# The values' transposes and the first logits one product later on TensorE, the first output unit between the two halves of the first probabilities

## The diff under test

Only TensorE's order changes. `value_windows` and `logits(0)` each stand behind one more piece of P3, the last piece of P4 stands ahead of `probs_T(0, 0)`, and `out_unit(0, 0)` stands between `probs_T(0, 0)` and `probs_T(0, 1)`, so that `logits(1)`, `values(0)` and `ya_totals(0)` come after it. The other engines' streams are as before.

```diff
             in_product("P3", 0)
+            in_product("P3", 1)
             value_windows(0)
             value_windows(1)
-            in_product("P3", 1)
+            in_product("P3", 2)
             value_windows(2)
             value_windows(3)
-            in_product("P3", 2)
+            in_product("P3", 3)
             logits(0)
-            in_product("P3", 3)
-            for i in IN_ORDER["P4"][:3]:
+            for i in IN_ORDER["P4"]:
                 in_product("P4", i)
             probs_T(0, 0)
-            in_product("P4", IN_ORDER["P4"][3])
-            probs_T(0, 1)
-            logits(1)
-            values(0)
-            ya_totals(0)
...
             out_unit(0, 0)
+            probs_T(0, 1)
+            logits(1)
+            values(0)
+            ya_totals(0)
             out_unit(0, 1)
             out_unit(1, 0)
             probs_T(1, 0)
```

## The program it belongs to

```python
h = rms_norm(x, mix_norm_g[l])
proj = h @ w_in[l]
u_a, v_a, q, k, v = jnp.split(proj, splits, axis=-1)
y_a = spatial_gating(u_a, v_a, sgu_ln_g[l], sgu_ln_b[l], sgu_w[l], sgu_b[l])
y_b = window_sink_attention(q..., k..., v..., sinks[l], rel_bias)   # window 128, per-head sinks
y_a = rms_norm(y_a, group_norm_g[l, :D_A])
y_b = rms_norm(y_b, group_norm_g[l, D_A:])
x = x + jnp.concatenate([y_a, y_b], axis=-1) @ w_out[l]
h = rms_norm(x, ffn_norm_g[l])
x = x + (jax.nn.silu(h @ w_gate[l]) * (h @ w_up[l])) @ w_down[l]
return rms_norm(x, final_norm_g)
```

## Where the time went without the edit

| what | value |
|---|---|
| device time, median of 3 (range) | 933.28 us (931.42 to 933.52) |
| the profiled execution: device time | 932.85 us |
| the profiled execution: span | 931.0 us |
| TensorE (PE) busy, share of the span | 913.9 us, 98% |
| VectorE (DVE) busy | 582.9 us, 63% |
| ScalarE (ACT) busy | 431.1 us, 46% |
| GpSimd (POOL) busy | 404.2 us, 43% |
| TensorE's share of the chain that ended last | 90% |

### One profiled run, no edit

One profiled execution on the slowest core, in us unless ns is written; L12 is line 12 of the kernel. 1 busy time (PEld: TensorE's weight loads), 2 busy tenths in 40 slices (PEclk: granted clock), 3 DMA queues, 4 the chain that ended last, 5 costly groups with the idle time before them and its releaser, 6 DMA issues.

```text
span 931.0 us, 11952 instructions
## 1 busy us (share of the span) xinstructions
PE 913.9 (98%) x4229; PEld 749.8 (81%) x4229; DVE 582.9 (63%) x772; ACT 431.1 (46%) x837; POOL 404.2 (43%) x396
## 2 busy tenths in 40 slices
PE   9999998899999999999999999999999999999996
PEld 7888886678778878888888888888888888888885
DVE  5659889876667966464553644636446676544763
ACT  6657546865655733333333324333334354443451
POOL 1459582522224287575675665845754000000031
PEclk9999999999999999999999999999999999999999
DMA  9797344312233343726437255273457996656642
GB/s 329 244 260 216 107 119 137 91 46 91 69 105 122 102 152 119 226 85 209 154 107 246 84 190 178 95 237 115 156 186 266 345 391 192 201 186 199 187 150 115
DMA packets 151487, 158.56 MB, mean 170 GB/s; under 512 B 27576, under 2 KB 109060, under 8 KB 151428
## 3 DMA queue, kind: packets, MB, share of 16 engines
q1 hardware_dynamic: 150756, 157.40, 52.6%
q10 hardware_dynamic: 672, 0.40, 0.1%
HBM read 117.26 MB, written 40.50 MB: 169 GB/s over the span
## 4 chain that ended last, share of the span: by engine, by line
PE 90%; DVE 3%; issue 3%; POOL 1%; ACT 1%; DMA 1%; DVEq 0%; POOLq 0%; SPq 0%; ACTq 0%
PE ps L862 28%; PE ps L864 28%; PE ps L863 28%; PE ps L1030 1%; PE ps L1053 1%; PE ps L978 1%; PE ps L1042 1%; PE ps L1125 1%; DVE P_lo L2107 1%; DMA A22s<-in_w_gate 1%; DMA wB_raw<-in_w_in 0%; PE ps L886 0%; POOL V L721 0%; DVE T_lo L2094 0%; ACT S L1478 0%
## 5 line engine op out<-in xcount | busy, mean ns | idle before, releaser
L2107 DVE TENSOR_TENSOR P_lo<-P_raw,P_hi 128x512 fp32r<-128x512 f32 x132 | 114.8, 884 | 86.3 <-ACT P_hi L1570 79.0
L862 PE MATMUL ps<-T_hi,P_hi 128*128 128x512 f32 x352 | 137.1, 389 | 0.0
L863 PE MATMUL ps<-T_lo,P_hi 128*128 128x512 f32 x352 | 136.9, 389 | 0.0
L864 PE MATMUL ps<-T_hi,P_lo 128*128 128x512 f32 x352 | 136.9, 389 | 0.0
L806 POOL TENSOR_TENSOR wd<-wd 128x256 f32<-128x256 f32 x88 | 80.6, 916 | 93.7 <-DMA wd<-in_w_down 88.6
L862 PE MATMUL ps<-rb_hi,ra_hi 128*128 128x512 f32 x308 | 119.8, 389 | 0.0
L863 PE MATMUL ps<-rb_lo,ra_hi 128*128 128x512 f32 x308 | 119.8, 389 | 0.0
L864 PE MATMUL ps<-rb_hi,ra_lo 128*128 128x512 f32 x308 | 119.8, 389 | 0.0
L1681 ACT ACTIVATE ra_hi<-ra 128x512 fp32r<-128x512 f32 x77 | 48.6, 632 | 98.4 <-DMA rb<-w_down_T 59.5
L654 POOL TENSOR_SCALAR late<-late 128x1 f32<-128x1 f32 x12 | 5.2, 434 | 193.3 <-ACT junk L1749 177.1
L2201 DVE TENSOR_TENSOR ra_lo<-ra,ra_hi 128x512 fp32r<-128x512 f32 x77 | 55.4, 719 | 37.7 <-ACT ra_hi L1681 37.3
(11 more groups left out here) (274 smaller groups left out, 2033.3 us busy)
## 6 DMA issues: line engine op xcount, KB each, us to landing
wd<-in_w_down SPq DMA_DIRECT2D x44, 256.0 KB, 3.3
w_down_T<-wd SPq DMA_DIRECT2D x22, 512.0 KB, 4.6
ra<-act_S SPq DMA_DIRECT2D x44, 256.0 KB, 2.7
rb<-w_down_T SPq DMA_DIRECT2D x44, 256.0 KB, 3.0
act_S<-Q SPq DMA_DIRECT2D x33, 256.0 KB, 3.7
ra<-act_A SPq DMA_DIRECT2D x33, 256.0 KB, 4.8
rb<-in_w_down SPq DMA_DIRECT2D x33, 256.0 KB, 5.5
P_raw<-in_w_gate SPq DMA_DIRECT2D x22, 256.0 KB, 3.7
```

What stands on the lines that cost most here:

```text
L862: mm(dst, lhs[0], rhs[0], start=start, stop=False, skip_group_check=onto)
L863: mm(dst, lhs[0], rhs[1], start=False, stop=False, skip_group_check=onto)
L864: return mm(dst, lhs[1], rhs[0], start=False, stop=stop, skip_group_check=onto)
L2107: tt(w_l[p, m][:], src[:], w_h[p, m][:].bitcast(F32), ALU.subtract).then_inc(w_split, 1)
```

## On the chip

About level: a run takes 0.4% more time than it did.

The changed kernel takes 936.16 us (median of 5 runs, 935.64 to 937.31) against 933.28 us before: a ratio of 1.004, 95% interval 1.0025 to 1.0055. It is slower by 2.9 us. In the profiled executions the span goes from 931.0 to 934.3 us, 3.3 us more, while TensorE's busy time goes only from 913.9 to 914.7 us.

The account below looks back on a forecast made before the run. TensorE was taken to bound the kernel almost everywhere, waiting for other engines in this stretch. The second tile's transpose moving from 182.14 to about 183.5 us, plus 1.7 us at half clock, gave about +3.1 us: 936.4 us, range 933.2 to 939.5.

Parts of the forecast that it names:

- the output unit's delay: First output unit ahead of the totals' transposes: totals' reduction at 173.9 us against 172.5, second tile's transpose at about 183.5.
- VectorE's steps ahead of it: Before the first output unit: VectorE's chain starts no earlier, and the low rows of y_a are finished at 167.94 us.
- the low clock: Behind the wait for the second tile's probabilities, some 4 us idle: TensorE falls to half clock, 1.7 us more.
- What sets the end: Second tile's probabilities: their transpose waits for VectorE's normalization, tied by its fixed order to the totals' transposes at 171.81 us.
- The step that failed: At the first logits: they still need ScalarE's value copies at about 149.5 us, so VectorE's chain starts no earlier.
- other side: Strongest way to a faster result: the clock holds, VectorE's and ScalarE's steps run a little earlier; about 934.0 us.
- The second fall of the clock: Ahead of the first output unit: a possible further fall of TensorE's clock, adding another 1.7 us.
- No slack behind: Behind the second tile's probabilities: TensorE's stream has no slack to take back the loss of about 3.1 us.

## Afterwards

### Why the prediction was right

**The main cause.** The first output unit now runs ahead of the transposes of y_a's totals on TensorE, and VectorE, in its fixed order, starts the second row tile's softmax only behind them. TensorE's wait for that tile's probabilities grows from 1.48 to 4.19 us: TensorE is done with the work ahead of it 1.94 us sooner (178.72 against 180.66 us), and the probabilities come 0.77 us later (182.91 against 182.14 us). Behind that wait TensorE runs at half clock (granted 0.50). In the profiled executions the later probabilities make 0.77 us and the clock 2.53 us (the work from there to the third tile's transposes took 15.09 us instead of 12.56): together the 3.30 us by which the span grew. With both of the changed kernel's waits filled with unused matmuls, the clock stayed at 1.00 in the profiled execution and the median was 933.98 us, against 936.16 with the change as it is and 933.28 before it (933.40 in the runs beside the filled kernel).

**The time and the direction.** 936.4 us was forecast and 936.16 measured. That the two lie so close is luck. Three terms of the sum were off and nearly cancelled: the output unit's delay was 1.75 us and not 1.4, VectorE's steps ahead of it ran 0.96 us sooner and not as before, and the low clock cost 2.53 us and not 1.7.

**What sets the end.** The prediction said that the second tile's probabilities wait for VectorE, and VectorE, in its fixed order, for the transposes of the totals. That held: with those four transposes alone moved behind the unit, the kernel before took 938.66 us instead of 933.22, and the probabilities came 2.78 us later, counted from VectorE's first normalization. Of the rest of the loss in its profile, 1.33 us lie ahead of that normalization, where the clock stayed low longer, and 1.56 us behind the probabilities.

**The size of the delay.** The sum from the low rows of y_a, the last input that the output unit waits for, to the reduction of the totals was 5.9 us (unit 2.7, transposes 0.5, logits 1.1, values 1.0, totals 0.6; from 167.9 it gives 173.8, where the prediction wrote 173.9). The trace has 6.31 us, from 166.97 to 173.28. Before, that way took 4.56 us (167.94 to 172.50). So the output unit in its new place costs the second tile 1.75 us (6.31 less 4.56), against 1.4 forecast. It costs less than its own 2.7 us because TensorE no longer waits 1.12 us ahead of the values.

**The step that failed.** The prediction held that the wait removed ahead of the first logits brings nothing on VectorE: "VectorE's chain starts no earlier", because the first logits still wait for ScalarE's copies. The logits did start at the same time (149.67 against 149.63 us), but VectorE's chain behind them ran 0.96 us ahead. It hung on two more things. One is the last piece of P3, which used to run behind the logits, in part at half clock, and ended at 155.34 us. The other is VectorE's subtraction just ahead of the add of that piece, which took 1.72 us and ended at 155.24; in the changed kernel it took 0.69. As the two ended within 0.1 us, taking away one alone would have brought at most some 0.2 us (an estimate from these ends); the change took away both. TensorE's last matmul of P3 in the kernel before, VectorE's timeline there, then VectorE's of the changed kernel:

```profile
154.94 0.40 PE L864 MATMUL ps<-hT_hi,wB_lo 128*128 128x512 f32 x1
```

```profile
153.52 1.72 DVE L1859 TENSOR_TENSOR wB_lo<-wB_raw,wB_hi 128x512 fp32r<-128x512 f32 x1
155.37 0.69 DVE L1882 TENSOR_TENSOR U<-ps,U 128x512 f32<-128x512 f32 x1
...
163.32 1.23 DVE L2019 TENSOR_TENSOR S<-S,small 128x1024 f32<-128x1024 f32 x1
```

```profile
153.44 0.69 DVE L1858 TENSOR_TENSOR wB_lo<-wB_raw,wB_hi 128x512 fp32r<-128x512 f32 x1
154.05 0.68 DVE L1881 TENSOR_TENSOR U<-ps,U 128x512 f32<-128x512 f32 x1
154.65 1.17 DVE L1858 TENSOR_TENSOR w_lo<-w_raw,wB_hi 128x512 fp32r<-128x512 f32 x1
```

The add of P3's last piece (`U<-ps,U`) comes at 154.05 us instead of 155.37. Before, ScalarE also idled 2.31 us for the same piece, ahead of splitting the last weights of P4 at 155.43 us; now it splits them at 153.06 without a wait. Of the 1.3 us, 0.96 reach the normalization. The prediction named this only on its other side, as steps that "run a little earlier". With the products and the logits reordered and the output unit left where it was, the gain is there alone: 12.68 instead of 13.69 us from logits to normalization, and 932.28 us against 933.22, though the interval of that ratio (0.9982 to 1.0) reaches 1.0. Hence the second tile came 0.77 us later (1.73 us more behind the normalization, 18.82 to 20.55, less 0.96 ahead of it), not about 1.4.

**The clock.** That a wait of some 4 us (measured 4.19) would bring TensorE to half clock was right; 1.7 us was too little for this execution. The figure fits the low clock of before, which ended near 153 us, 3.4 us after it was first seen. This time 0.50 lasted from 182.9 to 189.2 us and cost 2.53 us. Its price differs from one execution to another: the kernel with only the output unit moved has the same wait of 4.19 us and paid 1.46 us (14.02 against 12.56), so that 1.7 lies within what was seen. The kernel before pays such a price too, and not always. Of its 35 executions in the runs of the experiments, the eight with a mean granted clock of 0.998 took 931.42 to 932.19 us, the other 27, at 0.993 to 0.997, took 932.74 to 934.73. The 0.77 us of later probabilities are counted from a profile of the kernel before that lost clock itself, at its first logits (granted 0.53). The Trainium skill, "TensorE: Matmul & The Clock Gate", section "HAM oscillation — how this bites in real kernels", tells of matmul stretches that each start throttled after a wait; by that rule, the trace agrees, with 0.50 to 0.59 behind the waits of 4.17 and 4.19 us in three kernels.

**The second fall of the clock**, ahead of the first output unit, was named as a possible 1.7 us more. It did not come in the profile of the changed kernel (clock 1.00 behind 2.31 us of idle time); with 16 unused matmuls in the longer wait alone it did (0.58 behind 2.34 us) and delayed the second tile by 1.5 us.

**No slack behind.** Held: where the clock did not fall, the way from the second to the third tile's transposes is 12.56 us in every kernel, and the third tile's come 3.30 us later with the change (198.00 against 194.70 us), the same 3.3 us that the span shows at the end. In all seven traces the span ends 736.3 to 736.4 us behind these transposes.

**The other side.** 934.0 us was named for the case that the clock holds. With the clock held by added matmuls the kernel took 933.98 (933.16 to 935.11 in ten runs).

### What to carry to other kernels

When work is moved on the engine that is nearly always busy, look for what the other engines' fixed orders tie to the step that is pushed back: here four transposes of 0.66 us, which hardly count in the busy time, carried a whole tile's softmax. A wait that vanishes at one place is worth only as much as it brings forward the end of a later wait (here 2.79 us shrank to 0.21, and 0.96 us reached VectorE's normalization); the waits of one stretch are added up only after asking what ends the last of them. And a wait on TensorE has a second price behind it, the clock, which can exceed the delay that caused it (2.53 us behind 0.77) and which matmuls without a use can avoid.

### What the runs showed of the hardware

- Nearly equal waits at the same place had different ends: behind 2.31 us of idle time ahead of the first output unit the clock was 1.00, behind 2.34 us in another execution 0.58. The Trainium skill, "TensorE: Matmul & The Clock Gate", section "What's actually happening", says that the watch over TensorE's activity runs freely and does not start with the kernel; these two executions agree with that, but do not prove it. A window of the changed kernel shows the first case:

```profile
167.10:169.80 2.70, 2.69 (x12) 2.23 (x13) 1.45 (x2) 1.16 (x2) 2.27 (x2) 1.00 0.97 246
```

- The low clock lasts differently too. Behind nearly the same wait ahead of the first logits (2.79 and 2.95 us) it ended near 153 us in the kernel before and near 156 us in the one with the transposes of y_a's totals moved behind the first output unit. A window of that one, where the kernel before had 0.98:

```profile
153.00:156.00 3.00, 3.00 (x9) 2.32 (x8) 2.26 (x4) 0.28 (x1) 1.83 (x2) 0.50 0.03 8
```

- The same subtraction of 128x512 on VectorE took 1.72 us in the kernel before (153.52) and 0.69 us in the changed one (153.44). GpSimd ran its multiplication of 128x512 at that moment in both: 1.30 us from 153.40 in the first, 1.82 us from 153.45 in the second. One of the two was stretched each time, the one that began second; so it is in the other five traces, 1.65 to 1.68 us on VectorE in the two that keep the old order of products and logits, 1.82 or 1.83 us on GpSimd in the three that have the new. The Trainium skill, "SBUF — State Buffer", section "Who interferes with whom", says that a VectorE instruction with two inputs in SBUF and a GpSimd instruction that reads SBUF contend, and that the order of issue decides which of the two blocks; by that rule, the trace agrees: 153.40 is ahead of 153.52, and 153.44 ahead of 153.45. GpSimd's timeline of the kernel before, then of the changed one:

```profile
153.40 1.30 POOL L714 TENSOR_TENSOR vn<-vn,U 128x512 f32<-128x512 f32 x1
```

```profile
153.45 1.82 POOL L714 TENSOR_TENSOR vn<-vn,U 128x512 f32<-128x512 f32 x1
```
